# A shared ring of weight slots: nine lasting and four passing slots that join at layer 0's output projection, in place of five that join one head earlier

**Profiler page.** One profiled execution on the slowest core, in us unless ns is written; L12 is line 12 of the kernel. 1 busy time (PEld: TensorE's weight loads), 2 busy tenths in 40 slices (PEclk: granted clock), 3 DMA queues, 4 the chain that ended last, 5 costly groups with the idle time before them and its releaser, 6 DMA issues.

```text
span 381.4 us, 5498 instructions; the slowest of 8 cores (376.4 to 381.4 us)
## 1 busy us (share of the span) xinstructions
PE 357.5 (94%) x2148; PEld 293.8 (77%) x2148; DVE 266.5 (70%) x471; ACT 177.8 (47%) x205; POOL 1.1 (0%) x13
## 2 busy tenths in 40 slices
PE   8999999999999999999999999798999999963992
PEld 8644544597879798888877989698998899962782
DVE  2587889889796989897979978515496310048893
ACT  4464318784838293838377971014311000052771
POOL 1000000000000000000000000000000000000000
PEclk9999999999999999999999999999999999996898
DMA  7999999998887398767419950999999999999701
GB/s 207 330 337 343 337 301 334 286 290 290 260 242 253 110 275 280 195 230 201 179 34 268 345 182 19 282 316 347 338 337 311 330 334 340 343 310 297 235 1 55
DMA packets 28280, 98.25 MB, mean 258 GB/s; under 512 B 3152, under 2 KB 4320, under 8 KB 28256
## 3 DMA queue, kind: packets, MB, share of 16 engines
q1 hardware_dynamic: 27936, 96.86, 79.1%
q10 hardware_dynamic: 320, 1.06, 1.0%
HBM read 97.37 MB, written 0.53 MB: 257 GB/s over the span
## 4 chain that ended last, share of the span: by engine, by line
PE 73%; DMA 15%; DVE 5%; ACT 5%; issue 1%; SPq 1%; ACTq 0%; DVEq 0%
PE psum L1148 20%; PE psum L1072 11%; PE psum L1126 7%; DMA ring<-in_out 7%; PE psum L1273 5%; DMA ring<-in_pg 5%; PE psum L1223 4%; PE psum L1111 4%; PE psum L1113 4%; PE psum L1112 4%; PE psum L1109 4%; PE psum L1264 3%; DMA h<-in_x 2%; PE psum L1306 2%; PE psum L1307 2%; PE psum L1308 2%
## 5 line engine op out<-in xcount | busy, mean ns | idle before, releaser
L1148 PEld LDWEIGHTS psum<-h_tail,ring 128*128 128x128 f32 x576 | 75.2, 189 | 6.1 <-issue 3.8
L1148 PE MATMUL psum<-h_tail,ring 128*128 128x143 f32 (+1 forms) x576 | 76.1, 285 | 0.0
L701 DVE SCALAR_TENSOR_TENSOR ring<-ring,c_row 128x1024 f32<-128x1024 f32 x45 | 53.4, 1220 | 6.4 <-DMA ring<-in_mod_first 3.9
L1072 PE MATMUL psum<-h,w_first 128*128 128x512 f32 x96 | 42.1, 594 | 0.5 <-ACT h L478 0.5
L1072 PEld LDWEIGHTS psum<-h,w_first 128*128 128x128 f32 x96 | 18.0, 190 | 22.4 <-issue 21.7
L764 DVE SCALAR_TENSOR_TENSOR bufs<-bufs,params 128x1024 f32<-128x1024 f32 x24 | 30.8, 1282 | 1.5 <-ACT bufs L532 1.0
L1111 PE MATMUL psum<-h_hi,w_hi 128*128 128x512 f32 x64 | 30.3, 474 | 0.7 <-ACT bufs L542 0.7
L1012 DVE TENSOR_TENSOR ring_lo<-ring,w_hi 128x1024 fp32r<-128x1024 f32 x11 | 12.9, 1220 | 25.7 <-ACT w_hi L629 25.7
L1126 PE MATMUL psum<-bufs,raw_g 128*128 128x512 f32 x64 | 29.7, 592 | 0.0
L1264 PE MATMUL psum<-H,ring 128*128 128x143 f32 (+3 forms) x208 | 25.3, 281 | 1.0 <-ACT H L609 0.7
L1264 PEld LDWEIGHTS psum<-H,ring 128*128 128x128 f32 x208 | 24.7, 189 | 1.6 <-issue 0.9
(11 more groups left out here) (165 smaller groups left out, 581.0 us busy)
## 6 DMA issues: line engine op xcount, KB each, us to landing
ring<-in_tok SPq DMA_DIRECT2D x36, 512.0 KB, 5.8
ring<-in_mod_late SPq DMA_DIRECT2D x29, 512.0 KB, 8.9
ring<-in_out SPq DMA_DIRECT2D x22, 512.0 KB, 18.8
ring<-in_mod_first SPq DMA_DIRECT2D x16, 512.0 KB, 18.0
ring<-in_pv SPq DMA_DIRECT2D x13, 512.0 KB, 18.8
ring<-in_pg SPq DMA_DIRECT2D x11, 512.0 KB, 19.6
more<-in_out SPq DMA_DIRECT2D x10, 512.0 KB, 15.5
h<-in_x SPq DMA_DIRECT2D x8, 512.0 KB, 16.0
```

The lines of the kernel that those rows point to most:

```text
L701: nc.vector.scalar_tensor_tensor(out=slot(unit), in0=slot(unit), scalar=1.0, in1=c_row[:, :], op0=ALU.mult, op1=ALU.mult, accum_out=mods[: ...
L1072: ins_ = nc.tensor.matmul(psum[:, 2 * head + half, :], w_first[:, k, head * P:(head + 1) * P], h[:, k, cols], start=k == 0, stop=k == KB - 1)
L1148: ins_ = nc.tensor.matmul(psum[:, bank, 0:n], slot(unit)[:, k * P:(k + 1) * P], h_tail[:, k, ZN - n:], start=k == 0, stop=k == KB - 1)
```

**Starting point.**

| what | us |
|---|---|
| time, median of 3 runs (lowest to highest) | 382.06 (381.78 to 382.51) |
| profiled execution, its own time | 383.68 |
| span of its slowest core, core 6 (all cores 376.4 to 381.4) | 381.4 |
| busy: TensorE / VectorE / ScalarE | 357.5 / 266.5 / 177.8 |

**Computes.**

```python
def even_mixer(h, w_in, ..., w_out):                     # layer 0
    proj = h @ w_in                                      # xa, ga, gb_post, gc_pre, v, gb
    ya = rg_lru(causal_dwconv(xa, conv_w, conv_b), w_a, b_a, w_x, b_x, lam)
    yb = gb_post * causal_dwconv(gc_pre * v, sc_conv_w)
    y = jnp.concatenate([ya * silu(ga), yb * silu(gb)], axis=-1)
    return y @ w_out                                     # 2048 x 1024

def odd_mixer(h, w_in, w_grp, b_grp, scale, w_out):      # layer 1
    v, g = jnp.split(h @ w_in, 2, axis=-1)               # 1024 x 4096
    pooled = jnp.stack([causal_window_mean(v[group k], (2, 4, 8, 16)[k]) for k in range(4)])
    mixed = einsum('bsgc,gcd->bsgd', pooled - v, w_grp) + b_grp
    return (mixed * scale * silu(g)) @ w_out             # 2048 x 1024

def reference(x, c, ...):
    for layer in range(2):
        shift, scale, gate = split(silu(c) @ mod_w[layer] + mod_b[layer], 3)   # "modulations"
        h = rmsnorm(x, norm_g[layer]) * (1 + scale) + shift
        x = x + gate * (even_mixer, odd_mixer)[layer](h, ...)
    return rmsnorm(x, final_g)
```

**Modification.** The additional slots join later, at `out0` 4 instead of `tok` 35, and there are thirteen instead of five: nine lasting ones (`MORE`), and four passing ones (`EXTRA`) that lie where `Y1` and `SG` will be and leave the rotation at `pg` 0. Up to `out0` 3 all units turn through the 14 slots alone. The number of modulations per iteration becomes a table, whose values are the three of before; VectorE's loop is untouched.

```diff
-MORE = 5
+MORE = 9
+EXTRA = 4
@@
-LATE_AT = {j: range(3 * j, 3 * (j + 1)) for j in range(HEADS)}
+LATE_COUNTS = (3, 3, 3, 3, 3, 3, 3, 3)
+LATE_AT = {j: range(sum(LATE_COUNTS[:j]), sum(LATE_COUNTS[:j + 1])) for j in range(HEADS)}
@@
-    FIRST_MORE = AT["tok", len(KINDS) * (HEADS - 1)]
+    FIRST_MORE = AT["out0", 4]
     SLOT_OF, USES, FORMER = [], [], []
     turns = [(n, 0, None) for n in range(RING)]
     for n in range(len(UNITS)):
         if n == FIRST_MORE:
-            turns = [(RING + m, 0, None) for m in range(MORE)] + turns
+            turns = [(RING + m, 0, None) for m in range(MORE + EXTRA)] + turns
+        if n == AT["pg", 0]:
+            turns = [turn for turn in turns if turn[0] < RING + MORE]
         where, uses, former = turns.pop(0)
@@
             DIF = sb("DIF", [P, PB, OWN], F32, phase)
+            with ExitStack() as passing:
+                extra = sb("extra", [P, EXTRA, UNIT], F32, passing)
             Y1 = sb("Y1", [P, PB, OWN], F32, phase)
             SG = sb("SG", [P, GROUPS, HALF], F32, phase)
@@
-        slot_in = [sem(f"slot_in{n}") for n in range(RING + MORE)]
+        slot_in = [sem(f"slot_in{n}") for n in range(RING + MORE + EXTRA)]
@@
         def slot(unit):
             where = SLOT_OF[AT[unit]]
-            return ring[:, where, :] if where < RING else more[:, where - RING, :]
+            if where < RING:
+                return ring[:, where, :]
+            return more[:, where - RING, :] if where < RING + MORE else extra[:, where - RING - MORE, :]
```

**Estimate beforehand.** The prediction took the weight stream at 328 GB/s to bound the kernel from 240 to 340 us; five more units behind the same start add 8.0 us, 382.06 + 8.0 = 390.1; it predicted 390.0 us, range 387.0 to 393.5.

**Effect.** Run time went up by 2.2%.

The changed kernel took 390.54 us (median of four, 389.51 to 392.85) where the kernel before took 382.28 us beside it: a ratio of 1.0223, with a 95% interval from 1.0174 to 1.0271. It is slower by 8.3 us, well beyond the noise; whether by more than 2% the interval leaves open. The profiled execution after took 389.51 us, the fastest of its four, and the one before 383.68 us, above all four of its timed executions (381.78 to 383.03); so these two traces differ by 5.8 us, and the medians by 8.3.

A forecast was written before the change was run, and what follows sets the result against it.

The forecast's parts named there:

- Which load waits: In the weight queue, out0 2 instead of out0 7 waits for a head 6 modulation, landing at the same about 240.5 us.
- TensorE's hole: At the output projection, TensorE, done with two units at about 228 us, idles some 12.5 us instead of 2.2.
- The fall of the clock: TensorE perhaps 3 us later still, if its clock falls in the idle time at the output projection.
- That the hole is absorbed: TensorE alone about 9.8 us late, perhaps 3 more, absorbed by its 9.4 us idle ahead of the last projection.
- The sum: Five more units of 0.524 MB, 2.62 MB, at 328 GB/s behind the same starting point: the end moves by 8.0 us.
- A wrong name: Ahead of the last projection, the landing at 339.07 us was taken to be that of the first out1 unit.
- More slots: Behind out0 2, thirteen units follow without a wait, but more slots can't speed a stream that is saturated already.
- The rival: Deeper ring lands out1 early enough to hide all 9.4 us idle ahead of the last projection: 382 us; same-time chance 0.03.

**Why the prediction was right, and where a term was off.**

**The cause.** The change makes the kernel 8.3 us slower (390.54 against 382.28 us) because it lets the new slots join behind the unit that waits longest. SyncE issues all loads of weights on one queue, in order. The modulations of heads 6 and 7 are used by VectorE only behind the last recurrence, at 236 us. The load that reuses the first one's slot can't start sooner, and nothing queued behind it can. With 14 slots and five more from head 7 on, that load is `out0` 7; with 14 slots up to `out0` 4, it is `out0` 2. Five units of 0.524 MB are moved from the time before 236 us, when the DMA engines had room, to the time behind it, when they have none: they are busy from 240 to 340 us in both kernels, at 328 and 326 GB/s. The traces show both sides of it: up to 236 us the kernel before had moved 247 GB/s and the changed one 236, 2.6 MB less, and TensorE then stood idle from 227.5 to 239.5 us in the changed kernel. Three runs with one thing different from the changed kernel show the cause. With the slots joining at `out0` 2 the kernel took 367.85 and 370.70 us; with `out0` 3, 1.0208 times the kernel before, as slow as with `out0` 4; and with the slots joining at `out0` 4 but the modulations used earlier (four in each of heads 0 to 5, none in heads 6 and 7), 365.63 us. So late joining costs nothing by itself; it costs through the wait that shuts the queue.

The Trainium skill, page "DMA: Bandwidth & Descriptors", section "Anatomy of one DMA — SWDGE (gpsimd) path", says that DMA engines don't wait on semaphores, and that a wait stands on the issuing sequencer ahead of the dispatch. The trace agrees: SyncE's queue stood 30.4 us at one wait for VectorE, and the DMA engines' share between 226 and 236 us was 0.00.

**Which load waits.** The prediction said that the waiting load moves from `out0` 7 to `out0` 2 and that VectorE's order, and so the time at which the queue opens, stays. Right: on all eight cores TensorE did 28 matmuls of the output projection instead of 112 and then waited, and the modulation was used at 236.2 us, against about 236.7.

**TensorE's hole.** About 12.5 us of idle time at the output projection were forecast, against 2.2 before; it was 11.93 us. The fall of the clock was named as possible, at some 3 us: the clock stood at 1.2 GHz (0.50) at 238 to 242 us, after the idle time, and was back at 2.4 GHz (1.00) from 244 us on. The 148 matmuls behind the hole took 20.81 us; at 1.96 us for 16, as elsewhere in that stage, they would have taken 18.1, so the clock cost 2.7 us.

```profile
238.00:240.00 2.00, 0.52 (x2) 0.52 (x3) 2.00 (x5) 0.00 (x0) 0.00 (x0) 0.50 0.41 160
240.00:242.00 2.00, 2.00 (x10) 2.00 (x9) 1.97 (x5) 0.00 (x0) 0.00 (x0) 0.50 0.95 299
...
244.00:246.00 2.00, 2.00 (x17) 1.86 (x16) 0.00 (x0) 0.00 (x0) 0.00 (x0) 1.00 1.02 256
```

**That the hole is absorbed.** The prediction said that TensorE, 9.8 us late and perhaps 3 more by its clock, absorbs this in the idle time ahead of the last projection, as the stream of weight loads is later still. Right. TensorE entered layer 1 10.6 us late, at 275.14 instead of 264.52, and still waited 7.7 us ahead of the last projection (9.4 before). With only half of each `pg` unit loaded and the hole kept at 11.9 us, the changed kernel took 380.9 us instead of 390.5: that stream was the bound. But the two paths lie close. With the same loads left out of the kernel before, it took 0.9690 of its time, against 0.9960 for the changed one: 10.3 us less. So a faster stream behind the hole would have sped up both kernels and not have closed the gap between them.

**The sum.** Five units at 328 GB/s were put at 8.0 us from the same starting point. Both terms were a little off, in opposite directions. As the mean of the eight cores, the awaited `out0` unit (`out0` 7 before, `out0` 2 after) landed at 239.5 us instead of 240.2, 0.6 us earlier; from there to the landing of the second `out1` unit it took 105.2 us instead of 96.9, 8.3 us more for the five units; so the last projection began 7.7 us later (355.1 and 347.4) and the spans grew by 7.5 us (378.7 to 386.2). On core 6 by itself the shift is smaller: 339.07 - 240.55 = 98.5 us before and 345.94 - 239.48 = 106.5 us after, 7.9 us for five units, from a start 1.1 us earlier; the last projection began 6.9 us late and the span grew by 6.0 us (381.4 to 387.4). Core 6 was the latest of the eight cores before the change (its second `out1` unit landed 2.1 us behind their mean), and less so after it (1.2 us). The forecast of 390.0 us is within 0.6 us of the median; that it is so close is in part luck, as the two profiled executions alone, 5.8 us apart, would have given 388.

**A wrong name.** The prediction called the landing at 339.07 that of the first `out1` unit. It was the second; ScalarE's first rounding shows that the first landed at 336.99. The sum stands, as it takes the difference of the same unit's landings.

**More slots.** The prediction said that a deeper ring can't speed a saturated stream. Right for this kernel: with five late slots in place of nine and four it took 1.0211 times the kernel before, against 1.0223. The rival, by which the deeper ring would have hidden the idle time ahead of the last projection for a time of 382 us, did not come about, as that idle time was owed to the bytes behind 236 us: with half of each `pg` unit left out it fell from 9.4 to 1.1 us in the kernel before, and from 7.7 us to nothing in the changed one. The Trainium skill's page "HBM Reference", section "Specifications (TRN2)", gives about 358 GB/s for a core when both of a pair stream. The traces show 326 to 333 GB/s from 240 to 340 us on the eight cores of both kernels, at a DMA share of 0.99 to 1.01. That is some 8% less, and it is the measured rate that gives the time here; it doesn't change with the number of slots.

**What to carry to other kernels.**

In a queue that issues in order, find the load that waits longest, and count how many bytes stand ahead of it. In this kernel a bigger buffer gave only what it let be loaded before that wait ended, and slots that joined one unit behind it gave nothing: the step from 368 or 371 us to 1.02 times the kernel before lay between two neighbouring units. Before buffers are added, move the work that frees the slot, if the engine that does it has room: VectorE's six multiplies (1.22 us each), drawn forward by up to two iterations, brought the changed kernel 25 us. And where a stream and an engine are both nearly the bound, relieve one of them in both kernels: that shows what the other one costs.

**What the runs showed of the hardware that was not expected.**

TensorE's clock took unequal times to come back in the same place, from core to core of one execution. On core 6 the last projection followed an idle time of 9.4 us before the change and of 7.7 us after it. Both began at 0.50 of the full clock; before, it stayed there until about 355 us, 6 us behind the start, and after it the clock was back at about 359 us, 3 us behind the start. Before the change and after it:

```profile
352.00:355.00 3.00, 3.00 (x8) 2.32 (x8) 2.30 (x8) 0.63 (x1) 0.00 (x0) 0.50 1.01 305
```

```profile
358.00:360.00 2.00, 2.00 (x7) 1.57 (x7) 1.61 (x5) 0.35 (x1) 0.00 (x0) 0.67 0.91 274
```

The spread is the same in both executions, so it need not be the change's doing. From the start of the last projection to its first matmul at the full clock it took 3.0 to 6.1 us over the eight cores before the change, and 3.0 to 6.1 us after it. On core 6 it is most of the 0.9 us between the shift of the start of the last projection (6.9 us) and that of the end of the span (6.0 us). Why one core gets its clock back sooner than another, no run here shows.
